# Two bias rows formed by vector sums and one product by ones, and a last norm on ScalarE and VectorE

**Profile.** How to read it: one execution, slowest core, us unless ns; L and a number is a source line. 1 busy time by engine, 2 the same in 40 slices (tenths; PEclk the granted TensorE clock), 3 DMA queues, 4 the chain that set the end, 5 groups by cost and what they waited for, 6 DMA issues and landing times.

```text
span 509.4 us, 9557 instructions; the slowest of 8 cores (506.5 to 509.4 us)
## 1 busy us (share of the span) xinstructions
PE 491.2 (96%) x3709; PEld 480.1 (94%) x3709; DVE 393.8 (77%) x782; ACT 232.6 (46%) x424; POOL 122.6 (24%) x178
## 2 busy tenths in 40 slices
PE   5899997999999999999999999999999999999993
PEld 4789996899999999999999999999999999999993
DVE  2886876789997757955899885987777777779963
ACT  3433332333334235656567664654545456444530
POOL 4000152233432010012455293221122111101110
PEclk9999999999999999999999999999999999999997
DMA  7984987777995212296434766575566985167802
GB/s 212 307 270 128 255 267 238 254 251 268 311 272 201 80 43 84 82 252 226 125 125 146 188 197 185 160 214 195 174 194 194 312 284 171 57 223 260 288 2 83
DMA packets 30509, 99.04 MB, mean 194 GB/s; under 512 B 4224, under 2 KB 6656, under 8 KB 30464
## 3 DMA queue, kind: packets, MB, share of 16 engines
q1 hardware_dynamic: 24832, 80.81, 50.4%
q0 software_dynamic: 3184, 11.28, 7.2%
q10 hardware_dynamic: 2448, 6.35, 4.2%
HBM read 96.84 MB, written 1.58 MB: 193 GB/s over the span
## 4 chain that ended last, share of the span: by engine, by line
PE 79%; DMA 11%; DVE 5%; SPq 2%; issue 1%; ACT 1%; POOL 0%; DVEq 0%
PE banks L1825 16%; PE banks L1826 16%; PE banks L1827 16%; PE banks L1744 8%; PE banks L1745 8%; PE banks L1746 8%; DMA x_rows<-ada_cols 3%; DMA x_rows<-xr 3%; PE banks L1869 2%; DMA xp_both<-xT 2%; DMA x_raw<-xT 2%; DMA xs<-xsT 1%; DVE col_w L1094 1%; SPq L446 1%; PE banks L1695 1%
## 5 line engine op out<-in xcount | busy, mean ns | idle before, releaser
L1825 PE MATMUL banks<-h_hi,w_lo 128*128 128x260 f32 (+1 forms) x480 | 136.7, 285 | 0.0
L1826 PE MATMUL banks<-h_lo,w_hi 128*128 128x260 f32 (+1 forms) x480 | 135.4, 282 | 0.0
L1827 PE MATMUL banks<-h_hi,w_hi 128*128 128x260 f32 (+1 forms) x480 | 135.3, 282 | 0.0
L1231 DVE TENSOR_TENSOR w_lo<-raw,w_hi 128x1024 fp32r<-128x1024 f32 (+1 forms) x92 | 111.3, 1211 | 24.3 <-ACT w_hi L869 24.2
L869 ACT ACTIVATE w_hi<-raw 128x1024 fp32r<-128x1024 f32 (+1 forms) x92 | 95.4, 1039 | 75.3 <-PE banks L1827 66.1
L1744 PE MATMUL banks<-kw_hi,xp_lo 128*128 128x384 f32 (+2 forms) x288 | 93.8, 326 | 0.0
L1745 PE MATMUL banks<-kw_lo,xp_hi 128*128 128x384 f32 (+2 forms) x288 | 92.1, 320 | 0.0
L1746 PE MATMUL banks<-kw_hi,xp_hi 128*128 128x384 f32 (+2 forms) x288 | 92.1, 320 | 0.0
L1826 PEld LDWEIGHTS banks<-h_lo,w_hi 128*128 128x128 f32 x480 | 90.6, 189 | 0.0
L1827 PEld LDWEIGHTS banks<-h_hi,w_hi 128*128 128x128 f32 x480 | 90.5, 188 | 0.0
L1825 PEld LDWEIGHTS banks<-h_hi,w_lo 128*128 128x128 f32 x480 | 90.3, 188 | 0.0
(11 more groups left out here) (348 smaller groups left out, 858.3 us busy)
## 6 DMA issues: line engine op xcount, KB each, us to landing
raw<-w_up SPq DMA_DIRECT2D x44, 512.0 KB, 4.7
col_w<-ada_cols SPq DMA_DIRECT2D x43, 512.0 KB, 7.0
x_rows<-xr POOLq DMA_DIRECT2D x16, 512.0 KB, 7.6
raw<-w_in SPq DMA_DIRECT2D x16, 512.0 KB, 4.2
raw<-w_down SPq DMA_DIRECT2D x16, 448.0 KB, 6.1
xp_both<-xT ACTq DMA_DIRECT2D x11, 512.0 KB, 5.0
kw_raw<-kvg SPq DMA_DIRECT2D x8, 516.0 KB, 14.4
raw<-w_out SPq DMA_DIRECT2D x8, 512.0 KB, 5.1
```

The source lines that it names most:

```text
L1231: tt(w_lo[W_SLOT[r]][:, 0:n, :], raw[r % RAW_SLOTS][:, 0:n, :], w_hi[W_SLOT[r]][:, 0:n, :].bitcast(F32), ALU.subtract).then_inc(sem("lo_do ...
L1825: mm(out, wlo[:, kw, :], xhi[:, kx, :], start=start and n == 0, stop=False)
L1826: mm(out, whi[:, kw, :], xlo[:, kx, :], start=False, stop=False)
L1827: ins = mm(out, whi[:, kw, :], xhi[:, kx, :], start=False, stop=stop and n == len(ks) - 1)
```

**Timings so far.**

- time, median of 3: 511.6 us (509.92 to 511.61)
- profiled execution: 511.12 us, span 509.4 us on the slowest core
- TensorE busy: 491.2 us, 96% of the span
- VectorE busy: 393.8 us, 77%
- ScalarE busy: 232.6 us, 46%
- GpSimd busy: 122.6 us, 24%
- chain that ended last: TensorE 79%, DMA 11%, VectorE 5%
- ScalarE copy of 128x1024 (`w_hi`): 1039 ns mean
- VectorE multiply of 128x1024 with a sum (`mod_cols`): 1247 ns mean
- GpSimd `rs_c`, two powers, in the last norm: 1.25 us

**Reference program.**

```python
mod = jax.nn.silu(c) @ w_ada + b_ada
sh1, sc1, gt1, sh2, sc2, gt2 = jnp.split(mod, 6, axis=-1)
h = rmsnorm(x, g_norm1) * (1 + sc1) + sh1
proj = h @ w_in            # q, k, v, o, gates, u, vs
...
y = rmsnorm(x, g_final)    # at the end
```

**Patch.** The three sets of thin products for the rows go. For the prompt row VectorE sums the 8 blocks, each scaled by a column of `sh1`, into `bias`. For the sample row ScalarE scales each block by a column of `hs2` and GpSimd adds it to `sums_s`. Then one product by a matrix of ones per window and row sums over the partitions and spreads the result. `mod_cols`, `finish_tile` and the turns get other places in the order. In the last norm ScalarE takes a square root and VectorE the reciprocal, in place of an addition on VectorE and a power on GpSimd; two evacuations among the slabs change places with a split.

```diff
-COLS_AT = {7: 3, 8: 3, 9: 3, 10: 2, 11: 2, 12: 2, 13: 2}
+COLS_AT = {8: 3, 9: 3, 10: 3, 11: 3, 12: 3, 13: 2}
+FINISH_AT = {8: 2, 9: 2, 10: 2, 11: 2, 12: 3, 13: 2}
-THIN_AT = {(3, 4): 0, (5, 5): 1, (6, 1): 2, (6, 5): 3}
-TURN_AT = {(3, 6): 0, (4, 1): 1, (5, 7): 2, (6, 1): 3, (6, 3): 4, (6, 5): 5, (6, 7): 6, (7, 1): 7}
+THIN_AT = {(3, 4): 0}
+SCALED_AT = {6: (0, 1), 7: (2, 3), 8: (4, 5), 9: (6, 7)}
+TURN_AT = {(3, 6): 0, (4, 1): 1, (7, 1): 2, (7, 3): 3, (7, 5): 4, (11, 1): 5, (11, 3): 6, (11, 5): 7}
...
+            def sample_add(k):                                   # GpSimd
+                pool.wait_ge(sem("scaled"), k + 1)
+                if k > 1:
+                    pool.wait_ge(sem("sums_s"), k - 1)
+                pool.tensor_tensor(sums_s[:, :], sums_s[:, :], kw_raw[:, k, :], ALU.add).then_inc(sem("sums_s"), 1)
+
             for t in range(NP):
+                for k in SCALED_AT.get(t, ()):
+                    if k > 0:
+                        sample_add(k)
                 for n in ROWS_BESIDE[t]:
                     root(n)
                     if n + 2 < NT:
                         load_rows(n + 2)
...
-            roots(1, 0, TO)
-            roots(2, TO, TO + 1)
...
+            def sample_scaled(k):                                # ScalarE
+                act.wait_ge(sem("kw_lo"), KT)
+                act.wait_ge(sem("sums"), k + 1)
+                dst = sums_s[:, :] if k == 0 else kw_raw[:, k, :]
+                act.activation(dst, kw_raw[:, k, :], ACT.Copy, scale=hs2[:, k, 0:1]).then_inc(sem("scaled"), 1)
...
                     load_x(t + 2)
                 for n in now[-1:]:
                     thin_out(n)
+                for k in SCALED_AT.get(t, ()):
+                    sample_scaled(k)
...
+            for n, (c0, c1) in enumerate(((0, TO), (TO, TO + 1))):
+                act.wait_ge(sem("sum_ps"), n + 2)
+                act.activation(rs_m[:, c0:c1], banks[:, 4 + c0:4 + c1, 0], ACT.Sqrt, bias=eps[:, 0:1])\
+                    .then_inc(sem("rs_m"), 1)
...
-                ve.tensor_copy(sh_cols[:, :, 0], sh1[:, 0, :])
-                ve.tensor_copy(sh_cols[:, :, 1], hs2[:, :, 0]).then_inc(sem("sh_ready"), 1)
+            def prompt_sum(k):                                   # VectorE
+                if k == 0:
+                    ve.wait_ge(sem("kv_ps"), 4)
+                    ve.tensor_scalar(bias[:, :], kw_raw[:, 0, :], sh1[:, 0, 0:1], None, ALU.mult).then_inc(sem("sums"), 1)
+                else:
+                    ve.wait_ge(sem("sums"), k)
+                    stt(out=bias[:, :], in0=kw_raw[:, k, :], scalar=sh1[:, 0, k:k + 1], in1=bias[:, :], op0=ALU.mult,
+                        op1=ALU.add).then_inc(sem("sums"), 1)
...
-                    lhs, rhs = sh_cols, kw_raw[:, :, cols]
...
-                    ins = mm(bank[7][:, 0:w], rowsel[:, :], thin_sb[:, 0:w], start=True, stop=True)
+                    pe.wait_ge(sem("sums"), KT)
+                    pe.wait_ge(sem("mod_done"), i - 1)
+                    mm(turn_bank(i)[:, 0:w], ones[:, :], bias[:, cols], start=True, stop=True).then_inc(sem("turn_ps"), 1)
...
-                mm(bank[7][:, 0:w], rowsel_s[:, :], thin_sb[:, 0:w], start=True, stop=True).then_inc(sem("turn_ps"), 1)
+                pe.wait_ge(sem("sums_s"), KT - 1)
+                mm(turn_bank(i)[:, 0:w], ones[:, :], sums_s[:, cols], start=True, stop=True).then_inc(sem("turn_ps"), 1)
```

More of the change, by code:

```diff
@@ L90 @@
 N_BIAS = len(THIN)
-TURNS = [("m", 0), ("x", 0)] + [(kind, n) for n in range(1, N_BIAS) for kind in "ms"]
-THIN_AT = {(3, 4): 0, (5, 5): 1, (6, 1): 2, (6, 5): 3}
-TURN_AT = {(3, 6): 0, (4, 1): 1, (5, 7): 2, (6, 1): 3, (6, 3): 4, (6, 5): 5, (6, 7): 6, (7, 1): 7}
+TURNS = [("m", 0), ("x", 0)] + [(kind, n) for kind in "ms" for n in range(1, N_BIAS)]
+THIN_AT = {(3, 4): 0}
+SCALED_AT = {6: (0, 1), 7: (2, 3), 8: (4, 5), 9: (6, 7)}
+TURN_AT = {(3, 6): 0, (4, 1): 1, (7, 1): 2, (7, 3): 3, (7, 5): 4, (11, 1): 5, (11, 3): 6, (11, 5): 7}
 N_TURNS = len(TURNS)
@@ L248, in hybrid_step @@
         mask_ts, mask_st = new("mask_ts", [P]), new("mask_st", [P])
-        rowsel = new("rowsel", [P])
         half = new("half", [32])
@@ L253, in hybrid_step @@
         valid, neg = new("valid", [NP]), new("neg", [NP])
-        sh_cols = new("sh_cols", [KT, 32])
         KROW = take(H * P * 4)
@@ L259, in hybrid_step @@
         xs = new("xs", [KT])
-        thin_sb = new("thin_sb", [WIN])
+        thin_sb = new("thin_sb", [CW])
         mod_t = new("mod_t", [2])
@@ L270, in hybrid_step @@
         x3_lo = place("x3_lo", [P, KT, P], F32R, UNUSED)
+        sums_s = place("sums_s", [P, KVG], F32, UNUSED)
         put = within(UNUSED, UNUSED + 4256)
@@ L275, in hybrid_step @@
         H_T = take(2 * OWN * 4)
-        h_t, rowsel_s = place("h_t", [P, 2, OWN], F32, H_T), place("rowsel_s", [P, P], F32, H_T)
+        h_t = place("h_t", [P, 2, OWN], F32, H_T)
         v_picked = place("v_picked", [P, 3 * P], F32, H_T + P * 4)
@@ L296, in hybrid_step @@
         y_s = new("y_s", [KT])
+        eps = new("eps", [1])
         assert base + top[0] <= limit, base + top[0] - limit
@@ L317, in wide, with turn_bank @@
             return col.broadcast_to([col.shape[0], n])
+        def turn_bank(i):
+            return bank[6 + i % 2] if i > 1 else bank[7]
         def wins(t):
@@ L529, in _ @@
             for t, v in ((half, -0.5), (ones, 1.0), (after, 1.0), (upto, 1.0), (mask_ts, MASKED),
-                         (mask_st, MASKED), (rowsel, 0.0), (rowsel_s, 0.0)):
+                         (mask_st, MASKED)):
                 ins = pool.memset(t[tuple(slice(None) for _ in t.shape)], v)
@@ L536, in _ @@
             select(mask_st, ALU.is_gt, 0.0, 0, 1, -1).then_inc(sem("consts"), 1)
[L538 to L541, removed]
             load_rows(0)
@@ L710, in thin_out @@
             def thin_out(n):
-                act.wait_ge(sem("thin_ps"), n + 1)
+                act.wait_ge(sem("c_ps"), 3)
                 if n > 0:
@@ L776, in store_tile @@
                     act.wait_ge(sem("kw_lo"), KT)
-                    act.wait_ge(sem("thin_ps"), N_BIAS)
+                    act.wait_ge(sem("sums"), 1)
+                    act.wait_ge(sem("scaled"), 1)
+                if t == 7:
+                    act.wait_ge(sem("sums"), KT)
+                if 7 <= t < NP:
+                    act.wait_ge(sem("sums_s"), t - 6)
                 if t == NP:
@@ L948, in _ @@
             for s in range(1, N_IN + 1):
-                slab_out(s - 1)
+                if s != H:
+                    slab_out(s - 1)
                 if s not in SPLIT_LAST_HI:
                     split_hi(s + 2)
+                if s == H - 1:
+                    slab_out(s)
                 for step in beside.get(s, ()):
@@ L1014, in _ @@
                         final_square(n - 1)
+                    if (n, piece) == (KT - 1, 1):
+                        act.activation(junk[:, 0:1], ss[:, 0:1], ACT.Sqrt)
             final_square(KT - 1)
+            for n, (c0, c1) in enumerate(((0, TO), (TO, TO + 1))):
+                act.wait_ge(sem("sum_ps"), n + 2)
+                act.activation(rs_m[:, c0:c1], banks[:, 4 + c0:4 + c1, 0], ACT.Sqrt, bias=eps[:, 0:1])\
+                    .then_inc(sem("rs_m"), 1)
             for n in range(1, Y_PARTS, 2):
@@ L1038, in _ @@
             ve.memset(c_cols[:, :, :], 0.0).then_inc(sem("pads_set"), 1)
-            ve.memset(sh_cols[:, :, :], 0.0).then_inc(sem("pads_set"), 1)
+            ve.memset(eps[:, :], EPS)
             def mod_read(n):
@@ L1051, in mod_read @@
                     cols, n_cols = win(j)
-                    ve.tensor_copy(bias[:, cols], bank[7][:, 0:n_cols]).then_inc(sem("mod_done"), 1)
+                    ve.tensor_copy(bias[:, cols], turn_bank(i)[:, 0:n_cols]).then_inc(sem("mod_done"), 1)
                 if n + 1 == N_BIAS:
@@ L1057, in mod_read @@
                     link(tt(bias[:, 2 * HW:KVG], bias[:, 2 * HW:KVG], row_c[:, R_BG:R_BG + NG], ALU.add))
-                    ve.sem_inc(sem("bias_ready"), 1)
-                    ve.wait_ge(sem("bias_ready"), 1)
             def sample_read(w):
@@ L1064, in sample_read @@
                 ve.wait_ge(sem("mod_done"), TURNS.index(("s", 1 + w)))
-                ps, (w0, w1) = bank[7], WINS[w]
+                ps, (w0, w1) = turn_bank(TURNS.index(("s", 1 + w))), WINS[w]
                 for h in range(H):
@@ L1210, in sample_scale @@
                 link(tt(A1[:, 1, :], A1[:, 1, :], a_0[:, :], ALU.add))
+            for m in range(4, 6):
+                mod_cols(m, (1,))
             x_lo(3)
             sample_sum()
-            for m in range(4, N_SCALE):
+            for m in range(6, N_SCALE):
                 mod_cols(m, (1,))
@@ L1313, in _ @@
             mod_cols(10)
+            mod_cols(11)
             sample_mean()
             x_lo(5)
-            mod_cols(11)
             mod_cols(12)
             mod_cols(13)
+            mod_cols(14)
             x_lo(6)
-            mod_cols(14)
             shifts()
```

(73 more changed lines are left out.)

**Outcome.** Slower: a run takes 5.1% more time than it did.

| | before | after |
|---|---|---|
| time, median | 510.76 us (4 runs) | 536.62 us (4 runs, 533.35 to 540.34) |
| ratio to before | | 1.0509, 95% interval 1.0435 to 1.0582 |
| profiled execution, its span on the slowest core | 511.12 us, 509.4 us | 537.12 us, 535.4 us |
| TensorE busy | 491.2 us, 96% | 492.9 us, 92% |
| VectorE busy | 393.8 us | 411.4 us |

The kernel is slower by 5.1%, about 26 us. In some executions the cores of one die ran at a lower clock than the others; ratios and intervals leave those executions out.

The account below looks back on a forecast made before the run. TensorE was taken to bound the kernel where the change acts, one tile per 11.34 us. 511.6 - 6.9 (work removed from TensorE) + 12 (waits from late tile loads) = 517 us, range 504 to 527.

Parts of the forecast that it names:

- The work taken from TensorE: In TensorE's tile-after-tile key/value stretch: the shift-column wait and three sets of thin products go, saving 6.9 us.
- The 2.93 us wait for the shift columns: TensorE's wait among the key/value products, said to stand in the chain that ends last; its 2.93 us would go.
- The ring: ScalarE scaling, GpSimd adds, roots and row request, ScalarE square, tile request: about 17 us a lap against 11.34; 12 us waits.
- a third of the delay would be hidden: Tiles 7 to 10 slip some 17 us; two tiles of lead hide perhaps a third, some 12 us return as waits.
- What the adds cost beyond a ring of 17 us laps: GpSimd's adds for the sample row: about 5 us priced within a lap; no slowing of VectorE was counted.
- eight sums: Work added to VectorE, about 10 us, which it can place in its idle time.
- A wait for a read that stands behind the late split: TensorE's sample-row product waiting on VectorE's read in tile 11: the forecast had no such term.
- The last norm: The changed final norm at the kernel's end: counted as zero.
- the price of an add: On GpSimd: 258 columns took 0.74 us, so 1032 columns were estimated at 3 us.

**Why the prediction was wrong.**

The forecast was 517 us with a range up to 527 us; the kernel took 536.6 us. The main cause is GpSimd's seven adds for the sample row, and they cost twice: they delay the request for token rows, and they hold up VectorE. With the rows asked for first, the sample row read earlier and the adds left out, the kernel took 505.7 to 506.9 us, 0.6% less than before. With the adds made, ahead of the request for rows, and the early read, it took 3.4% more than before; these two kernels are some 20 us apart. The place of the read adds 8 us.

- **The work taken from TensorE (forecast 6.9 us): about 3 us came of it.** The 2.93 us wait for the shift columns was in the trace of the slowest core alone; on the other seven cores TensorE did not wait there, and only the thin products, some 4 us, could go. On those seven cores ScalarE's store of tile 13 came 121.8 us after that of tile 3. Without adds, on cores 2 to 5, it came 117.3 us after, 4.5 us less. Of these 1.5 us are given back before the store of tile 14 (13.3 us after that of tile 13, before 11.8 us), where TensorE waits 1.3 us for the gates. That leaves 3 us, as the time of the kernel without adds does.
- **The ring: the mechanism right, and its price right for the lap that was assumed.** The ring runs from a scaled block over GpSimd's adds, its request for token rows and ScalarE's square of them to the request for a tile and the next scaled block. The forecast was a lap of 17 us and 12 us of waits coming back. With GpSimd's order as in the change but tiny operations in place of the adds, and the early read, laps averaged 16.2 to 17.3 us on the eight cores, and the kernel took 517.3 to 518.5 us, 2.3% or 12 us more than without the ring. That a third of the delay would be hidden was a guess, so the close agreement is partly luck. In the changed kernel itself the laps were longer, 17.9 to 18.9 us: in the traced core its two roots with their requests took 2.8 to 6.0 us, where the forecast counted 2 us, and a pair of adds 4.9 to 6.6 us, where it counted 5 us.
- **What the adds cost beyond a ring of 17 us laps (counted as nothing): the step that failed.** The forecast gave the adds a price in the ring alone, about 5 us of a lap. Of VectorE it wrote only that it gains eight sums, which it can place in its idle time. The sums themselves fit, as the run without adds shows. But the adds are not work beside VectorE: an operation of VectorE that takes 1.22 us mostly took 3.0 to 4.0 us beside an add of 1,032 columns. With the rows asked for first and the early read, VectorE was busy 112.8 of 114 us, TensorE waited 5.6 us for splits, and the kernel took 1.4% more than before, against 0.6% less without the adds: 10 us. With the ring, real adds in place of the tiny operations took the ratio from 1.017 to 1.0342, some 9 us. There VectorE was not full (in the changed kernel 87.9 of 114 us), and the trace shows longer laps and some splits that themselves ran beside an add; how much each of the two cost is not shown. The Trainium skill bears on the slowing: "GPSIMD Engine Reference", section "1. Specifications", says that GpSimd's way to SBUF is shared with VectorE and contends with its instructions that have two SBUF inputs. The trace agrees: multiplications and subtractions of two SBUF tiles were mostly lengthened by 1.8 to 2.8 us, and a copy of 344 columns from PSUM in the middle of two adds took 0.51 us, as it does without them (0.52 us before).
- **A wait for a read that stands behind the late split (not in the forecast, so counted as nothing): it failed here too.** TensorE's third product for the sample row needs the bank that VectorE frees by its first read, and VectorE reads after the split of tile 12, two tiles' finishing and two columns. The late tile therefore stopped TensorE in tile 11 for 18.8 us and not only at the start of tile 12. With the read moved ahead of the split alone, the ratio to before went from 1.0509 to 1.0342, some 8 us. Summed up by the runs: 3 us saved, and 12, 9 and 8 us added, gives the 26 us measured.
- **The last norm (counted as zero): small.** From the last column sum to the product that spreads the root it took 0.54 us (528.06 to 528.60 us) instead of 1.04 us (501.40 to 502.44 us), 0.5 us less.

The slowing of VectorE could have been read in the kernel before, from two rows of the timeline near the end (start us, us, instruction), where an add of 258 columns overlaps a multiplication:

```profile
488.77 0.97 POOL L669 TENSOR_TENSOR sq_sum<-sq_sum,sq 128x258 f32<-128x258 f32 x1 [6.77 <-ACT sq L1003]
...
489.15 1.67 DVE L1094 SCALAR_TENSOR_TENSOR col_w<-col_w,c_rows 128x1024 f32<-128x1024 f32 x1
```

The multiplication takes 1.67 us in place of 1.22 us, and the add runs until 489.74 us. The forecast took the price of an add from a row like the first and did not look for what else ran.

**What to carry to other kernels.**

Moving work from a busy TensorE to an idle GpSimd is not free where VectorE runs close to full on SBUF tiles: count a wide GpSimd operation as VectorE time too, and look for a row of the trace where both overlap. Before counting a wait as saved, look whether the other cores have it as well: the 2.93 us wait stood in one core of eight. When work is put into an engine's queue, follow what stands behind it there: a request for data behind it can close a ring over several engines, and a ring longer than the pace of the stage falls behind by its excess at every lap. A read that frees a bank belongs ahead of work that can be late.

**What the runs showed of the hardware.**

GpSimd's add of 128x1032 float32 took 2.4 to 3.2 us (median 2.8 us) in the changed kernel, and VectorE's operation on two SBUF tiles mostly lost 1.8 to 2.8 us beside one, while a copy from PSUM lost nothing. TensorE's idle time cost more than the wait itself. In the changed kernel TensorE stood idle from 167 us until its wait of 18.8 us ended at 185.9 us. From 172 to 188 us the granted clock was 0.50 of full speed, the lower of its two levels (1.2 and 2.4 GHz), and from 190 us it was 1.00 again. The 304-column product after the wait took 1.35 us; with the read made early and the rows asked for first, where no such wait stands ahead of it, the same product took 0.67 us.
